# A two-layer mLSTM and short-convolution step on 8 cores: norms' sums and roots placed elsewhere in the first phase, and the last squares of each residual added up by TensorE

## The chip, the cores and the metric

One Trainium2 chip, eight cores, one launch. Each core runs the same program on its own tokens; nothing is exchanged. The metric is the device time of the slowest core in microseconds (us).

## The reference, cut to what matters

Two groups (a prompt of 1024 tokens, eight samples of eight tokens) pass through two layers. Everything is float32, D is 1024.

```python
def rmsnorm(x, g):
    x32 = x.astype(jnp.float32)
    y = x32 * lax.rsqrt(jnp.mean(x32 * x32, axis=-1, keepdims=True) + EPS) * g.astype(jnp.float32)
...
for layer in range(DEPTH):
    xn = rmsnorm(x, norm_mix[layer])
    if layer % N_MIXERS == 0:
        y, C, n, m = mlstm_mixer(xn, ...)      # q, k, v, o and gates from xn @ w_in, a scan over the tokens
    else:
        y, b = conv_mixer(xn, ...)
    x = x + y
    x = x + swiglu(rmsnorm(x, norm_ffn[layer]), w_ffn_gate_up[layer], w_ffn_down[layer])
return rmsnorm(x, norm_final), ...
```

So there are five norms of a core's own tokens, and in the first layer one more per token of the whole prompt, since keys, values and gates of all earlier tokens enter the state.

## The kernel before, in words

A core owns W = 140 columns: 8 sample tokens (RS, SAMPLE) and twice 66 prompt tokens (QA, QB). Arrays lie transposed, features on 128 partitions, in KD = 8 blocks.

Each engine has a program of its own, written out in order; the engines meet at counting semaphores. An instruction that waits holds up all that stands behind it on its engine. The order of the code is the order of the work.

**First phase (0 to 58 us).** The loop over `j` takes the prompt's eight tiles of 128 tokens. For each, SyncE loads the raw tile (`load_tile`), ScalarE writes its high half (`tile_high`, xd_hi), VectorE its low half (`tile_low`, xd_lo), and TensorE multiplies both with the key, value and gate weights (`state_tile`, by `three`: 16 matmuls high, then 8 low). Besides, each tile's tokens need a mean square: ScalarE squares the tile (`tile_squares`), VectorE sums over the eight blocks (`tile_sum`, a reduction into s_xs), TensorE sums over the partitions with a column of ones (`tile_ms`, semaphore xs_full), VectorE forms the mean (s_ms_x), and GpSimd takes the power -1/2 (s_r_x). Tiles 8 and 9 are the core's own local tokens; their roots go through `local_rms` (TensorE turns them into a row) into the row gates. `square_sums(0)`, `mean_square(0)`, `rsqrt(0)` and `rms_rows(0)` do the same for the core's own 140 columns: TensorE sums, VectorE forms the mean s_ms, GpSimd takes the root s_rc, TensorE spreads it as a row, VectorE copies it to s_rb.

**Gates (58 to 80 us).** TensorE does the eight query units (`unit(U_Q + u)`, 8 matmuls each), and behind the third of them `gate_sums`, cumulative sums of the forget gates, which needs s_lfs. That is the end of a chain: s_ms_x of all eight tiles, GpSimd's root r_x, s_zg, ScalarE's exponential and logarithm s_gf, s_lf, s_lfs. VectorE also reads ten numbers of a small table into registers (`value_load`): three each for group_of, weights_of and tile_of and one for others. They choose addresses of instructions that come after 80 us.

**The rest.** Query blocks, scores, weighted sums, values, output gates, then the feed-forward layers, the convolution and the second feed-forward. Weights come as pieces of 512 KB through a ring of seven (`piece`, s_ring), each loaded when the piece seven before it is used. Each of four residuals (`residual(n)`) adds eight units into x. VectorE adds block m (`x`), scales it (`xg`), and adds up the squares that ScalarE makes (`squares_sum` into ssq); TensorE then sums over partitions (`square_sums(n)`), two feed-forward units later for n = 1 to 3, and as the last thing but one for n = 4, when nothing else is left.

## Time and profile before

| | |
|---|---|
| median of 3 runs | 568.29 us (568.13 to 568.88) |
| the profiled execution's own time | 568.13 us |
| its span on the slowest core (core 4) | 566.3 us |
| spans of all cores | 544.2 to 566.3 us |
| TensorE busy | 544.0 us (96%) |
| VectorE, ScalarE, GpSimd busy | 205.9, 110.1, 16.4 us |
| HBM | 231 GB/s over the span |

The span runs from the first to the last instruction of one core, the time also over what lies around it. The granted clock is a share of TensorE's full speed. In the views PE is TensorE, PEld its weight load, DVE VectorE, ACT ScalarE, POOL GpSimd, SP SyncE; a trailing q is the engine's sequencer. A float32 matmul stands in the trace as two records, so `x4` can be two matmuls.

### The profile page before, as it was taken

The numbers are of one execution on the slowest core, as the hardware profiler recorded it, in microseconds if no ns is written. First come the engines' busy times: TensorE is split into PE (matmuls) and PEld (weight loads), VectorE is DVE, ScalarE is ACT, GpSimd is POOL, SyncE is SP. The second block draws the span as 40 slices with busy tenths as digits, with TensorE's granted clock in tenths as the row PEclk, the third lists the DMA queues.
The fourth block names the chain that finished last, engine by engine and source line by source line (L and its number), as shares of the span: only waits on it lengthen the run. The fifth ranks groups of instructions, "written<-read, shape, count | busy, mean of one in ns | idle before, by whom it ended". The sixth has DMA issues, their size and how long they took to land.

```text
span 566.3 us, 10337 instructions; the slowest of 8 cores (544.2 to 566.3 us)
## 1 busy us (share of the span) xinstructions
PE 544.0 (96%) x4314; PEld 533.7 (94%) x4314; DVE 205.9 (36%) x574; ACT 110.1 (19%) x239; POOL 16.4 (3%) x37
## 2 busy tenths in 40 slices
PE   2999899999999999999999999999999999999994
PEld 2989898999999989999999999999999999999994
DVE  3895455782223224322222211135342322221112
ACT  4652416642441110100000000000001100000000
POOL 0000100002000011000000000000000000000000
PEclk9999999888888888889999999999999999999999
DMA  8875379543953657977999999988999999998971
GB/s 213 273 210 201 113 194 322 198 124 94 277 180 100 199 155 211 253 222 249 271 276 279 266 267 271 278 289 260 278 283 274 295 282 277 269 282 250 281 237 42
DMA packets 37400, 131.56 MB, mean 232 GB/s; under 512 B 4334, under 2 KB 5122, under 8 KB 37098
## 3 DMA queue, kind: packets, MB, share of 16 engines
q1 hardware_dynamic: 36720, 127.81, 76.1%
q0 software_dynamic: 624, 3.09, 2.0%
q8 instruction: 35, 0.57, 0.4%
q14 instruction: 11, 0.09, 0.1%
q10 hardware_dynamic: 10, 0.00, 0.0%
HBM read 128.54 MB, written 2.34 MB: 231 GB/s over the span
## 4 chain that ended last, share of the span: by engine, by line
PE 68%; issue 23%; DVE 2%; ACT 1%; DVEq 1%; POOL 1%; POOLq 0%; ACTq 0%
PE acc L1113 43%; PE acc L1341 3%; PE acc L1142 3%; PE acc L1146 2%; PE acc L1143 2%; PE acc L1227 2%; PE acc L1283 2%; PE acc L1284 2%; PE acc L1287 2%; PE acc L1325 1%; PE acc L1308 1%; PE acc L1379 1%; PE acc L1181 1%; POOL s_rc L434 0%; DVE s_xs L689 0%
## 5 line engine op out<-in xcount | busy, mean ns | idle before, releaser
L1113 PE MATMUL acc<-s_xg,s_ring 128*128 128x140 f32 x2048 | 256.4, 288 | 0.0
L1113 PEld LDWEIGHTS acc<-s_xg,s_ring 128*128 128x128 f32 x2048 | 253.4, 195 | 1.0 <-issue 0.5
L1113 PE MATMUL acc<-s_hid,s_ring 128*128 128x140 f32 x704 | 84.2, 283 | 0.0
L1113 PEld LDWEIGHTS acc<-s_hid,s_ring 128*128 128x128 f32 x704 | 84.0, 190 | 0.0
L1038 DVE TENSOR_TENSOR s_tg<-acc,s_rb 128x140 f32<-128x140 f32 x44 | 13.3, 303 | 110.2 <-PE acc L1113 110.1
L627 ACT ACTIVATE s_sg<-s_tg 128x140 f32<-128x140 f32 x44 | 14.1, 320 | 156.9 <-DVE s_tg L1038 156.7
L1019 DVE TENSOR_TENSOR s_x<-s_x,acc 128x140 f32<-128x140 f32 x32 | 9.5, 298 | 94.6 <-PE acc L1113 94.6
L619 ACT ACTIVATE s_sq<-s_x 128x140 f32<-128x140 f32 x32 | 10.2, 320 | 155.6 <-DVE s_x L1019 155.6
L1113 PE MATMUL acc<-s_hmix,s_ring 128*128 128x140 f32 x256 | 34.0, 300 | 0.0
L1113 PEld LDWEIGHTS acc<-s_hmix,s_ring 128*128 128x128 f32 x256 | 33.8, 206 | 0.0
L684 DVE TENSOR_TENSOR s_xd_lo<-s_xd_raw,s_xd_hi 128x1024 fp32r<-128x1024 f32 x17 | 20.7, 1219 | 5.6 <-ACT s_xd_hi L479 4.8
L697 DVE TENSOR_TENSOR s_xt_lo<-s_xt_raw,s_xt_hi 128x1152 fp32r<-128x1152 f32 x8 | 10.9, 1358 | 26.8 <-ACT s_xt_hi L494 26.8
L1283 PE MATMUL acc<-s_p_halves,s_xt_hi 128*128 128x264 f32 x72 | 20.6, 317 | 0.0
L1142 PE MATMUL acc<-s_qp_hi,s_xd_hi 128*128 128x264 f32 (+1 forms) x72 | 20.2, 310 | 0.0
L1143 PE MATMUL acc<-s_qp_lo,s_xd_hi 128*128 128x264 f32 (+1 forms) x72 | 19.8, 306 | 0.0
L1284 PE MATMUL acc<-s_p_halves,s_xt_hi 128*128 128x264 f32 x72 | 19.8, 306 | 0.0
L1142 PE MATMUL acc<-s_kvw_hi,s_xd_hi 128*128 128x394 f32 x56 | 19.6, 351 | 0.0
L1143 PE MATMUL acc<-s_kvw_lo,s_xd_hi 128*128 128x394 f32 x56 | 19.1, 342 | 0.0
L1341 PE MATMUL acc<-s_pxs,s_ring 128*128 128x140 f32 x128 | 18.9, 317 | 0.0
L1341 PEld LDWEIGHTS acc<-s_pxs,s_ring 128*128 128x128 f32 x128 | 18.7, 222 | 0.1
L479 ACT ACTIVATE s_xd_hi<-s_xd_raw 128x1024 fp32r<-128x1024 f32 x16 | 16.7, 1051 | 8.0 <-PE acc L1146 6.8
L1227 PE MATMUL acc<-s_q,s_ring 128*128 128x140 f32 x128 | 16.8, 289 | 0.7 <-DVE s_qp_lo L704 0.7
(257 smaller groups left out, 529.8 us busy)
## 6 DMA issues: line engine op xcount, KB each, us to landing
s_ring<-wgu SPq DMA_DIRECT2D x88, 512.0 KB, 5.5
s_ring<-wdn SPq DMA_DIRECT2D x32, 512.0 KB, 5.6
s_ring<-wci SPq DMA_DIRECT2D x24, 512.0 KB, 5.6
s_ring<-wdn SPq DMA_DIRECT2D x16, 384.0 KB, 4.8
s_xd_raw<-xu SPq DMA_DIRECT2D x9, 512.0 KB, 4.6
s_xt_raw<-xt SPq DMA_DIRECT2D x8, 576.0 KB, 7.4
s_ring<-wq SPq DMA_DIRECT2D x8, 512.0 KB, 9.3
s_ring<-wkt SPq DMA_DIRECT2D x8, 512.0 KB, 5.2
```

Source lines behind the costliest of these rows:

```text
L479: a.activation(xd_hi[:, c % 2], xd_raw[:, slot], ACT.Copy).then_inc(s["xd_hi"], 1)
L627: a.activation(sg[:, n % 2, :], tg[:, n % 2, :], ACT.Sigmoid).then_inc(s["sg_ready"], 1)
L684: v.tensor_tensor(xd_lo[:, c % 2], xd_raw[:, slot], xd_hi[:, c % 2].bitcast(F32), ALU.subtract).then_inc(s["xd_lo"], 1)
L1038: v.tensor_tensor(tg[:, n % 2, :], place(first + 2 * j), rb[:], ALU.mult).then_inc(s["unit_free"], 1)
L1113: last = mm(place(u), ring[:, p % RING, k, :], operand[:, k0 + k, :], start=k0 + k == 0, stop=p == i["end"] - 1 and k == n - 1)
L1142: mm(out, hi[:, k, :], m_hi(k), start=k == 0, stop=False)
L1143: mm(out, hi[:, k, :], m_lo(k), start=False, stop=False)
L1146: last = mm(out, lo[:, k, :], m_hi(k), start=False, stop=k == KD - 1)
L1227: last = mm(out, ring[:, p % RING, 2 * h + e, :], q[:, 2 * h + e, :], start=e == 0, stop=e == 1)
L1283: mm(out, xt_hi[:, d % 2, u, :], p_hi[:, u].rearrange("p h n -> p (h n)"), start=u < 2, stop=False)
L1284: mm(out, xt_hi[:, d % 2, u, :], p_lo[:, u].rearrange("p h n -> p (h n)"), start=False, stop=False)
L1341: last = mm(acc[:, wv_bank[h], W * e:W * (e + 1)], ring[:, p % RING, k, :], pxs[:, k, h, :], start=k == 0, stop=k == KD - 1)
```

## The change

Four things, all a matter of order, of a split and of one sum:

1. In the first phase `square_sums(0)` goes behind tile 3 (it was behind tile 2), `rms_rows(0)` behind tile 4 (it was behind tile 3), and VectorE's `mean_square(0)` and `rms_rows(0)` go later among its tile sums.
2. Mean and root of tiles 0 to 5 are formed ahead, in instructions of their own; only tiles 6 and 7 remain for the second pair.
3. `local_rms`, `tile_ms(6)` and `tile_ms(7)` go inside the last state tile, between its 16 high and its 8 low matmuls. Six of VectorE's ten table loads go to the very start, the other four stay where they were.
4. In `residual(n)` VectorE no longer adds the squares of block 7 to ssq. TensorE sums them with two more matmuls on sq itself, and VectorE adds the squares of block 6 ahead of scaling block 7.

```diff
--- before.py
+++ after.py
@@ -434,10 +434,12 @@
                 g.tensor_tensor(rc[:], ms[:], halfneg[:, 0:2], ALU.pow).then_inc(s["rc_ready"], 1)
 
             rsqrt(0)
+            pool.wait_ge(s["msx_ready"], 1)
+            g.tensor_tensor(r_x[:, 0:6], ms_x[:, 0:6], halfneg[:, 0:6], ALU.pow).then_inc(s["rx_ready"], 1)
             pool.wait_ge(s["msl_ready"], 1)
             g.tensor_tensor(r_x[:, BLOCKS:BLOCKS + 2], ms_x[:, BLOCKS:BLOCKS + 2], halfneg[:, 0:2], ALU.pow).then_inc(s["rl_ready"], 1)
-            pool.wait_ge(s["msx_ready"], 1)
-            g.tensor_tensor(r_x[:, 0:BLOCKS], ms_x[:, 0:BLOCKS], halfneg[:, 0:BLOCKS], ALU.pow).then_inc(s["rx_ready"], 1)
+            pool.wait_ge(s["msx_ready"], 2)
+            g.tensor_tensor(r_x[:, 6:BLOCKS], ms_x[:, 6:BLOCKS], halfneg[:, 6:BLOCKS], ALU.pow).then_inc(s["rx_ready"], 1)
             pool.wait_ge(s["state_full"], 1)
             pool.dma_start(cs[:], t["state_c"]).then_inc(s["cs_ld"], 16)
             pool.wait_ge(s["xd_lo"], BLOCKS + TILES)
@@ -720,6 +722,9 @@
                 dve.wait_ge(s["p_hi"], u + 1)
                 v.tensor_tensor(p_lo[:, u], ptmp[:, u % 2], p_hi[:, u].bitcast(F32), ALU.subtract).then_inc(s["p_lo"], 1)
 
+            dve.wait_ge(s["table_ld"], 16)
+            group_of = [v.value_load(table[0:1, T_G + i:T_G + i + 1], min_val=0, max_val=1) for i in range(OPEN)]
+            weights_of = [v.value_load(table[0:1, T_O + i:T_O + i + 1], min_val=0, max_val=(OPEN - 1) * SETS + H) for i in range(OPEN)]
             dve.wait_ge(s["gains_ld"], 16)
             for k in range(2):
                 state_weights_low(k)
@@ -741,33 +746,34 @@
             dve.wait_ge(s["ones_ready"], 11)
             tile_low(4)
             tile_sum(3)
-            mean_square(0)
             tile_sum(4)
             tile_low(5)
+            mean_square(0)
             tile_sum(BLOCKS)
-            rms_rows(0)
-            link(v.tensor_tensor(xns[:], xg[:, :, 0:QUAD], rb[:, 0:QUAD].unsqueeze(1).broadcast_to([P, KD, QUAD]), ALU.mult))
             dve.wait_ge(s["gate_ld"], 16)
             v.tensor_tensor(w_gate[:], w_gate[:], gains[:, G_MIX0, :].unsqueeze(2).broadcast_to([P, KD, GW]), ALU.mult).then_inc(s["gate_ready"], 1)
             tile_sum(5)
             tile_low(6)
+            rms_rows(0)
+            link(v.tensor_tensor(xns[:], xg[:, :, 0:QUAD], rb[:, 0:QUAD].unsqueeze(1).broadcast_to([P, KD, QUAD]), ALU.mult))
             tile_sum(BLOCKS + 1)
             tile_low(7)
             tile_sum(6)
+            dve.wait_ge(s["xs_full"], 7)
+            v.tensor_scalar(ms_x[:, 0:6], acc[:, 7, 0:6], 1.0 / D, EPS, ALU.mult, ALU.add).then_inc(s["msx_ready"], 1)
+            tile_sum(7)
             dve.wait_ge(s["ident_ld"], 16)
             v.tensor_copy(pick[0:H], ident[0:H, 0:H]).then_inc(s["pick_ready"], 1)
             v.tensor_copy(pick[GF:GF + H], ident[GF:GF + H, GF:GF + H]).then_inc(s["pick_ready"], 1)
             dve.wait_ge(s["xs_full"], 8)
             v.tensor_scalar(ms_x[:, BLOCKS:BLOCKS + 2], acc[:, 2, 0:2], 1.0 / D, EPS, ALU.mult, ALU.add).then_inc(s["msl_ready"], 1)
-            tile_sum(7)
-            dve.wait_ge(s["table_ld"], 16)
-            group_of = [v.value_load(table[0:1, T_G + i:T_G + i + 1], min_val=0, max_val=1) for i in range(OPEN)]
-            weights_of = [v.value_load(table[0:1, T_O + i:T_O + i + 1], min_val=0, max_val=(OPEN - 1) * SETS + H) for i in range(OPEN)]
             tile_of = [v.value_load(table[0:1, T_T + i:T_T + i + 1], min_val=0, max_val=OPEN - 1) for i in range(OPEN)]
             others = v.value_load(table[0:1, T_B:T_B + 1], min_val=0, max_val=OPEN)
 
             R = lambda i: rows[0:H, i, :]
             parts = (RLA, RLB, RS)
+            dve.wait_ge(s["xs_full"], BLOCKS + 2)
+            v.tensor_scalar(ms_x[:, 6:BLOCKS], acc[:, 7, 6:BLOCKS], 1.0 / D, EPS, ALU.mult, ALU.add).then_inc(s["msx_ready"], 1)
             dve.wait_ge(s["rl_ready"], 1)
             v.tensor_tensor(r2_loc[:], r_x[:, BLOCKS:BLOCKS + 2], r_x[:, BLOCKS:BLOCKS + 2], ALU.mult)
             dve.wait_ge(s["rrow_full"], 1)
@@ -775,14 +781,12 @@
             step(v.tensor_copy(rows[0:GW, 7, DS:ROWS], acc[0:GW, 2, 0:2 * P]))
             dve.wait_ge(s["rowg_full"], 1)
             step(v.tensor_tensor(rows[0:GW, 0, :], acc[0:GW, 3, 0:ROWS], rows[0:GW, 7, :], ALU.mult))
-            dve.wait_ge(s["xs_full"], BLOCKS + 2)
-            v.tensor_scalar(ms_x[:, 0:BLOCKS], acc[:, 7, 0:BLOCKS], 1.0 / D, EPS, ALU.mult, ALU.add).then_inc(s["msx_ready"], 1)
             dve.wait_ge(s["rpack_ld"], 16)
             v.scalar_tensor_tensor(out=R(3), in0=R(0), scalar=b_li, in1=neg_r, op0=ALU.add, op1=ALU.add)
             step(v.tensor_scalar(R(1), rows[GF:GF + H, 0, :], b_lf, None, ALU.add))
             v.scalar_tensor_tensor(out=R(2), in0=R(1), scalar=-1.0, in1=R(1), op0=ALU.mult, op1=ALU.max).then_inc(s["row_arg"], 1)
 
-            dve.wait_ge(s["rx_ready"], 1)
+            dve.wait_ge(s["rx_ready"], 2)
             dve.wait_ge(s["cpack_ld"], 16)
             dve.wait_ge(s["kv_out"], BLOCKS)
             link(v.tensor_tensor(zg[:], kvo[:, :, DK + DVH:KVN], r_x[:, 0:BLOCKS].unsqueeze(2).broadcast_to([P, BLOCKS, GX]), ALU.mult))
@@ -1006,7 +1010,7 @@
             def squares_sum(n, m):
 
                 dve.wait_ge(s["sq_ready"], 2 + KD * (n - 1) + m + 1)
-                done = 1 + (KD - 1) * (n - 1) + m
+                done = 1 + (KD - 2) * (n - 1) + m
                 if m > 1:
                     dve.wait_ge(s["ssq_ready"], done - 1)
                 v.tensor_tensor(ssq[:], sq[:, 0, :] if m == 1 else ssq[:], sq[:, m, :], ALU.add).then_inc(s["ssq_ready"], 1)
@@ -1017,11 +1021,12 @@
                 for m in range(KD):
                     full(first + m)
                     v.tensor_tensor(x[:, m, :], x[:, m, :], place(first + m), ALU.add).then_inc(s["unit_free"], 1)
+                    if m == KD - 1:
+                        squares_sum(n, m - 1)
                     dve.wait_ge(s["unit_free"], first + m + 1)
                     v.tensor_scalar(xg[:, m, :], x[:, m, :], gains[:, gain, m:m + 1], None, ALU.mult).then_inc(s["xg_ready"], 1)
-                    if m > 1:
+                    if 1 < m < KD - 1:
                         squares_sum(n, m - 1)
-                squares_sum(n, KD - 1)
                 mean_square(n)
                 rms_rows(n)
 
@@ -1122,16 +1127,19 @@
             def square_sums(n):
                 if n:
                     pe.wait_ge(s["unit_free"], RESIDUAL[n - 1][0] + 4)
-                pe.wait_ge(s["ssq_ready"], 1 + (KD - 1) * n)
+                pe.wait_ge(s["ssq_ready"], 1 + (KD - 2) * n)
+                pe.wait_ge(s["sq_ready"], 2 + KD * n)
                 for bank, at, m in zip(norm_banks(n), (0, P), (P, W - P)):
-                    last = mm(acc[0:m, bank, 0:1], ssq[:, at:at + m], ones[:, 0:1], start=True, stop=True)
+                    last = mm(acc[0:m, bank, 0:1], ssq[:, at:at + m], ones[:, 0:1], start=True, stop=n == 0)
+                    if n:
+                        last = mm(acc[0:m, bank, 0:1], sq[:, KD - 1, at:at + m], ones[:, 0:1], start=False, stop=True)
                 last.then_inc(s["ssq_full"], 1)
 
             def rms_rows(n):
                 pe.wait_ge(s["rc_ready"], n + 1)
                 token_rows(acc[:, norm_banks(n)[0], 0:W], rc).then_inc(s["rrows_full"], 1)
 
-            def three(out, c, moving, ready=None):
+            def three(out, c, moving, ready=None, between=None):
 
                 hi, lo = xd_hi[:, c % 2], xd_lo[:, c % 2]
                 m_hi, m_lo = moving
@@ -1141,6 +1149,8 @@
                         ready(k)
                     mm(out, hi[:, k, :], m_hi(k), start=k == 0, stop=False)
                     mm(out, hi[:, k, :], m_lo(k), start=False, stop=False)
+                if between:
+                    between()
                 pe.wait_ge(s["xd_lo"], c + 1)
                 for k in range(KD):
                     last = mm(out, lo[:, k, :], m_hi(k), start=False, stop=k == KD - 1)
@@ -1162,10 +1172,10 @@
                     last = mm(out, xd_lo[:, 0, k, :], kvw_hi[:, k, :], start=False, stop=k == KD - 1)
                 last.then_inc(s["tile_full"], 1)
 
-            def state_tile(j):
+            def state_tile(j, between=None):
                 if j > 2:
                     pe.wait_ge(s["kv_out"], j - 2)
-                three(acc[:, kv_bank(j), 0:KVN], j, (lambda k: kvw_hi[:, k, :], lambda k: kvw_lo[:, k, :])).then_inc(s["tile_full"], 1)
+                three(acc[:, kv_bank(j), 0:KVN], j, (lambda k: kvw_hi[:, k, :], lambda k: kvw_lo[:, k, :]), None, between).then_inc(s["tile_full"], 1)
 
             def tile_ms(c):
                 i = squared.index(c)
@@ -1231,7 +1241,7 @@
                 pe.wait_ge(s["pick_ready"], 2)
                 pe.wait_ge(s["rows_lo"], 2)
                 pe.wait_ge(s["unit_free"], KD)
-                pe.wait_ge(s["msx_ready"], 1)
+                pe.wait_ge(s["msx_ready"], 2)
                 for h, bank in enumerate((0, 1, 2, 7)):
                     mm(acc[:, bank, 0:3 * W], pick[:, h:h + 1].to_broadcast([GW, P]), row_halves[:], start=True, stop=True).then_inc(s["bc_full"], 1)
 
@@ -1399,28 +1409,33 @@
                 if j == 0:
                     first_tile()
                     pe.wait_ge(s["ones_ready"], 11)
-                else:
+                elif j < BLOCKS - 1:
                     state_tile(j)
                 if j == 2:
                     tile_ms(0)
-                    square_sums(0)
                 if j == 3:
                     tile_ms(1)
                     tile_ms(2)
-                    pe.wait_ge(s["ident_ld"], 16)
-                    rms_rows(0)
+                    square_sums(0)
                 if j == 4:
                     tile_ms(3)
                     tile_ms(4)
+                    pe.wait_ge(s["ident_ld"], 16)
+                    rms_rows(0)
                 if j == 5:
                     row_gates()
                     tile_ms(8)
                     tile_ms(5)
                 if j == 6:
                     tile_ms(9)
-            local_rms()
-            tile_ms(6)
-            tile_ms(7)
+
+            def last_sums():
+                pe.wait_ge(s["msx_ready"], 1)
+                tile_ms(6)
+                tile_ms(7)
+                local_rms()
+
+            state_tile(BLOCKS - 1, last_sums)
             for u in range(KD):
                 if u == 0:
                     pe.wait_ge(s["rb_ready"], 1)
@@ -1428,7 +1443,7 @@
                 if u == 2:
                     pe.wait_ge(s["row_step"], 2)
                 if u == 3:
-                    pe.wait_ge(s["msx_ready"], 1)
+                    pe.wait_ge(s["msx_ready"], 2)
                 unit(U_Q + u, xg)
                 if u == 2:
                     gate_sums()
```

VectorE in the program of before, from the sum of tile 6 (s_xsq) over the local tokens' mean (s_ms_x 128x2) and the sum of tile 7 (s_hmix) to the table loads, of which one stands, and what follows them up to the mean of all eight tiles:

```order
L689 TENSOR_REDUCE s_xs<-s_xsq 128x128
L758 CAST s_pick<-s_ident 4x4
L759 CAST s_pick<-s_ident 4x4
L761 TENSOR_SCALAR s_ms_x<-acc 128x2
L689 TENSOR_REDUCE s_xs<-s_hmix 128x128
L764 TENSOR_LOAD s_table
...
L772 TENSOR_TENSOR s_r2_loc<-s_r_x 128x2
L774 COPY s_rows<-s_rb 36x8
L775 COPY s_rows<-acc 36x256
L779 TENSOR_SCALAR s_ms_x<-acc 128x8
```

In the changed program, from the same sum on; the loads left out are three:

```order
L691 TENSOR_REDUCE s_xs<-s_xsq 128x128
L763 TENSOR_SCALAR s_ms_x<-acc 128x6
L691 TENSOR_REDUCE s_xs<-s_hmix 128x128
L766 CAST s_pick<-s_ident 4x4
L767 CAST s_pick<-s_ident 4x4
L769 TENSOR_SCALAR s_ms_x<-acc 128x2
L770 TENSOR_LOAD s_table
...
L776 TENSOR_SCALAR s_ms_x<-acc 128x2
L778 TENSOR_TENSOR s_r2_loc<-s_r_x 128x2
L780 COPY s_rows<-s_rb 36x8
L781 COPY s_rows<-acc 36x256
```

The mean of six tiles stands ahead of tile 7's sum, the local mean behind it, four loads are left instead of ten, and the second mean (128x2) stands ahead of the row gates' work instead of behind it.

TensorE before, from the last high matmul of tile 7 to the gate sums; s_xs are the tiles' sums, s_r_x the local roots, s_xg with s_ring the query units:

```order
L1143 MATMUL acc<-s_kvw_lo,s_xd_hi 128x394
L1146 MATMUL acc<-s_kvw_hi,s_xd_lo 128x394 x8
L1189 MATMUL acc<-s_ident,s_r_x 36x128 x2
L1174 MATMUL acc<-s_ones,s_xs 128x1 x2
L1113 MATMUL acc<-s_xg,s_ring 128x140 x24
L1195 MATMUL acc<-s_lfs,s_cpack 128x81
```

And in the changed program:

```order
L1151 MATMUL acc<-s_kvw_lo,s_xd_hi 128x394
L1184 MATMUL acc<-s_ones,s_xs 128x1 x2
L1199 MATMUL acc<-s_ident,s_r_x 36x128 x2
L1156 MATMUL acc<-s_kvw_hi,s_xd_lo 128x394 x8
L1118 MATMUL acc<-s_xg,s_ring 128x140 x24
L1205 MATMUL acc<-s_lfs,s_cpack 128x81
```

The four small matmuls stand ahead of the eight low ones instead of between the tile and the query units.

VectorE at the end of the last residual, before: s_x is the sum, s_xg its scaled copy, s_ssq the squares' sum, s_ms the mean.

```order
L1019 TENSOR_TENSOR s_x<-s_x,acc 128x140
L1021 TENSOR_SCALAR s_xg<-s_x,s_gains 128x140
L1012 TENSOR_TENSOR s_ssq<-s_ssq,s_sq 128x140 x2
L647 TENSOR_SCALAR s_ms<-acc 128x1
L647 TENSOR_SCALAR s_ms<-acc 12x1
```

And in the changed program:

```order
L1023 TENSOR_TENSOR s_x<-s_x,acc 128x140
L1016 TENSOR_TENSOR s_ssq<-s_ssq,s_sq 128x140
L1027 TENSOR_SCALAR s_xg<-s_x,s_gains 128x140
L649 TENSOR_SCALAR s_ms<-acc 128x1
L649 TENSOR_SCALAR s_ms<-acc 12x1
```

Between the last addition to x and the mean there is one addition of squares instead of two, and it stands ahead of the scaling.

## Rows read from the trace of the kernel before

**Rows 1.** Cores of the kernel before: span, mean granted clock
```profile
core 3: 544.2 us, clock 0.994
...
core 4: 566.3 us, clock 0.942
...
core 5: 566.1 us, clock 0.939
```

**Rows 2.** Waits, TensorE of core 4: total, times, longest
```profile
PE acc L1195 <- DVE s_lfs L797: 2.5, 1, 2.5
```

**Rows 3.** Timeline, TensorE, 27 to 35 us: start, us, instruction [idle before it]
```profile
27.54 0.51 PE L1127 MATMUL acc<-s_ones,s_ssq 128*128 128x1 f32 x4 [0.40 <-DVE s_ssq L739]
...
27.98 0.45 PE L1142 MATMUL acc<-s_kvw_hi,s_xd_hi 128*128 128x394 f32 x1
...
32.40 0.50 PE L1174 MATMUL acc<-s_ones,s_xs 128*128 128x1 f32 x4
...
34.23 0.29 PE L1119 MATMUL acc<-s_ident,s_rc 128*128 128x128 f32 x1 [1.33 <-POOL s_rc L434]
```

**Rows 4.** Timeline, VectorE and GpSimd, 33 to 37 us
```profile
33.21 1.95 DVE L689 TENSOR_REDUCE s_xs<-s_xsq 128x128 f32<-128x1024 f32 x1
...
35.09 1.20 DVE L684 TENSOR_TENSOR s_xd_lo<-s_xd_raw,s_xd_hi 128x1024 fp32r<-128x1024 f32 x1
...
33.36 0.72 POOL L434 TENSOR_TENSOR s_rc<-s_ms,s_halfneg 128x2 f32<-128x2 f32 x1 [13.84 <-DVE s_ms L647]
```

**Rows 5.** Timeline, TensorE, 56 to 80 us
```profile
56.05 1.61 PE L1146 MATMUL acc<-s_kvw_hi,s_xd_lo 128*128 128x394 f32 x8
...
57.50 0.38 PE L1189 MATMUL acc<-s_ident,s_r_x 128*36 128x128 f32 x2
...
58.08 5.97 PE L1113 MATMUL acc<-s_xg,s_ring 128*128 128x140 f32 x48
...
66.59 0.42 PE L1195 MATMUL acc<-s_lfs,s_cpack 128*128 128x81 f32 x2 [2.54 <-DVE s_lfs L797]
...
68.59 5.73 PE L1113 MATMUL acc<-s_xg,s_ring 128*128 128x140 f32 x32
...
76.25 4.02 PE L1113 MATMUL acc<-s_xg,s_ring 128*128 128x140 f32 x32
```

**Rows 6.** Windows of 2 us, core 4: busy of PE, PEld, DVE, ACT, POOL, granted clock, DMA
```profile
70.00:72.00 2.00, 2.00 (x11) 2.00 (x10) 0.00 (x0) 0.00 (x0) 0.00 (x0) 0.50 0.00 0
```

**Rows 7.** Timeline, VectorE, 7 to 67 us
```profile
7.77 1.17 DVE L678 SCALAR_TENSOR_TENSOR s_kvw_lo<-s_kvw_raw,s_gains,s_kvw_hi 128x394 fp32r<-128x394 f32 x2 [7.77 <-ACT s_kvw_hi L514]
...
60.16 0.16 DVE L772 TENSOR_TENSOR s_r_loc<-s_r_x 128x2 f32<-128x2 f32 x1 [4.73 <-issue]
...
63.30 0.24 DVE L788 TENSOR_TENSOR s_zg<-s_kvo,s_r_x 128x80 f32<-128x80 f32 x1 [0.72 <-POOL s_r_x L440]
...
66.25 0.19 DVE L797 TENSOR_TENSOR s_lfs<-s_lf,s_cpack 128x40 f32<-128x40 f32 x1
```

**Rows 8.** Tile s_table: its loads, ns min/median/max, first and last start us
```profile
L1397 PEldq TENSOR_LOAD <-s_table x3: 306/310/491, 2.0 to 3.5; - x3
...
L764 DVEq TENSOR_LOAD <-s_table x3: 311/314/555, 53.3 to 54.8; - x3
```

**Rows 9.** Timeline, ScalarE, 45 us
```profile
45.62 1.06 ACT L479 ACTIVATE s_xd_hi<-s_xd_raw 128x1024 fp32r<-128x1024 f32 x1 [1.13 <-DMA s_xd_raw<-xd]
```

**Rows 10.** Windows of 20 us, core 4, columns as in rows 6
```profile
220.00:240.00 20.00, 20.00 (x141) 20.00 (x141) 5.05 (x20) 2.24 (x7) 1.52 (x2) 0.81 0.96 262
...
260.00:280.00 20.00, 20.00 (x171) 20.00 (x170) 5.15 (x20) 1.60 (x5) 0.00 (x0) 1.00 0.86 269
```

**Rows 11.** Timeline, all engines, 558 to 561 us, the last residual
```profile
558.25 0.30 DVE L1019 TENSOR_TENSOR s_x<-s_x,acc 128x140 f32<-128x140 f32 x1 [4.40 <-PE acc L1113]
...
558.58 0.32 ACT L619 ACTIVATE s_sq<-s_x 128x140 f32<-128x140 f32 x1 [4.92 <-DVE s_x L1019]
...
559.64 0.48 PE L1127 MATMUL acc<-s_ones,s_ssq 128*128 128x1 f32 x4 [1.43 <-DVE s_ssq L1012]
...
560.16 0.21 DVE L647 TENSOR_SCALAR s_ms<-acc 128x1 f32<-128x1 f32 x2 [0.67 <-PE acc L1127]
```

**Rows 12.** Timeline, TensorE, 435 us, the third norm's sums
```profile
435.12 0.41 PE L1127 MATMUL acc<-s_ones,s_ssq 128*128 128x1 f32 x4
```

## The prediction

> **What bounds the kernel now.** The page comes first: TensorE is busy for 544.0 us of a span of 566.3, so only its idle time, its clock and its own instructions can move the end. The view of the cores comes next: core 4 ends last, with a mean granted clock of 0.942, core 5 close behind, and core 3 ends 22 us earlier at 0.994 [rows 1]. The waits of TensorE on core 4 name what it stood still for once the first weights were there; the largest is 2.5 us for s_lfs, ahead of the gate sums [rows 2]. The timeline places the others: 0.40 us for the squares' sum at 27 us and 1.33 us for the root at 34 us [rows 3], and 1.43 us at the very end [rows 11]. Last, the windows of 2 us show what the long wait costs on top: from about 68.5 us the granted clock is 0.50 (1.2 instead of 2.4 GHz) [rows 6]. The 32 records from 68.59 us are busy for 5.73 us, the 32 from 76.25 us, at full clock, for 4.02 [rows 5]. That is 1.7 us lost behind the wait of 2.54. Behind the wait of 1.33 us records went on at full pace.
>
> **Edit 1, the own columns' norm.** Before, TensorE met square_sums(0) right behind tile 2, at 27.14 us, and stood for 0.40 us. Now tile 3 comes in between (4.42 us, from 27.98 to 32.40), and the sum, ready at 27.5, is no longer waited for. Gain 0.40 us.
>
> The root: TensorE now reaches rms_rows(0) at 27.14 + 4.42 (tile 3) + 0.37 (two tile sums) + 0.44 (the squares' sums, 27.54 to 27.98) + 4.42 (tile 4) + 0.37 = 37.16 us [rows 3]. The 0.37 is what is left of the 0.58 between 57.50 and 58.08 if the two turned roots take 0.22 [rows 5], an estimate. The mean: before, it stood between two tile sums just ahead of 33.21 us, and GpSimd started at 33.36. Now a tile sum (1.88 us from 33.21 to 35.09) and a low half (1.13) stand ahead of it, so it comes 3.0 us later, GpSimd at 36.4, root ready at 37.1 [rows 4]. TensorE then waits about 0.1 us. Gain 1.33 - 0.1 = 1.23 us. Bounds: 0.8 (GpSimd to TensorE takes another 0.4) and 1.33.
>
> What lies behind these on VectorE: the low half of tile 5 is now ready at 36.1 us, and TensorE wants it at 37.5. The low half of tile 7 hangs on its transfer: ScalarE waited for it until 45.62 us [rows 9]. That doesn't move, and TensorE wants it at 51.4, so it stays covered. The query units thus start at 58.08 - 1.63 = 56.45 us.
>
> **Edit 2, means, loads and roots for the gates.** In the trace VectorE did nothing for 4.73 us before 60.16 us, for no releaser that shows ("issue") [rows 7]. The rows of the table loads explain it: the first was issued at 53.3 us, while the sum of tile 7 still ran [rows 8], and ten of them fill the time to 60.16, 0.69 us each. Everything to s_lfs follows from there: s_zg at 63.30, the last s_lfs at 66.25 [rows 7], TensorE at 66.59 [rows 5].
>
> After the change VectorE does: low half of tile 7 at 46.7 us, 1.13; sum of tile 6, 1.95; mean; sum of tile 7, 1.95; two picks and the local mean, 0.4: 52.2 us. Four loads are 4 x 0.69 = 2.8, so 55.0 us at the latest; they can start while the last sum runs, as they did before. TensorE does its 16 high matmuls until 56.05 - 1.63 = 54.42 [rows 5] and then the sums of tiles 6 and 7, to 54.8. The second mean is at 55.0 and its root at 55.9 (GpSimd took 0.72 us for two columns [rows 4]). The local root lies ahead of all this, the row is turned at 55.0 to 55.2. From s_r2_loc to s_zg was 3.14 us, of which 0.72 was the wait for the root of eight columns, now ready, and 0.1 the mean: 2.3 remain, so s_zg is at 57.5 us. The last tile ends at 56.5 us, so ScalarE has copied it out by then. From s_zg to TensorE's start was 66.59 - 63.30 = 3.29, so the gate sums could start at 60.8. TensorE arrives at 56.45 + 5.97 = 62.4. Slack 1.6 us: the wait of 2.54 us goes as a whole, and with it the half clock, 1.7 us more. What would be late next is s_ex behind the gate sums; 1.6 us of slack stand before that too.
>
> The six loads moved to the start: TensorE loads from the same table from 2.0 us on [rows 8], so it has landed by then. Six loads end at about 6.2 us. VectorE's first work started at 7.77, on ScalarE [rows 7]. Cost nothing, covered by the wait for weights, with 1.6 us to spare; without this cover they would cost 4.1 us.
>
> **Edit 3, the sums inside the last tile.** The same four small matmuls, 0.58 us, in another place. Cost nothing by themselves. They wait for sums and roots ready before 54.4; if the local root were late, the eight low matmuls and the query units would stand behind it. The mean has TensorE's sum by 51.4 and VectorE at 52.2, the root takes 0.7: 53.1. Spare 1.3 us.
>
> **Edit 4, residuals.** The last one: before, addition to x at 558.25, scaling, two additions of squares, TensorE at 559.64 [rows 11]. Now one addition of squares ahead of the scaling, ready by 558.9; ScalarE's square runs from 558.58 to 558.90, so TensorE starts at about 559.05: 0.59 us earlier. But it does four matmuls instead of two. Two (four records) cost 0.41 us [rows 12] to 0.44 [rows 3]. Net gain 0.18; bounds 0 and 0.4 (the new matmuls at half that price). For n = 1 to 3 nothing waited there (the sums stand two units behind the residual), so the two added matmuls are pure cost: 3 x 0.40 = 1.2 us, bounds 0.6 and 1.3. Scaling of block 7 comes 0.2 to 0.3 us later, but the following unit wants that block only at its eighth matmul, some 1.7 us in; nothing.
>
> **Sum.** -0.40 - 1.23 - 2.54 - 1.7 - 0.18 + 1.2 = -4.85 us on core 4, against the profiled 568.13: 563.3. That execution lies 0.16 below the median of the runs, which leaves 563.3 to 563.4. Cores 0, 1 and 5 lose the same waits, so the order of the cores stays.
>
> **A third clock level.** In the windows core 4 is granted 0.81 from about 97 to 257 us; two of them stand in the rows. Between 220 and 240 us it does 141 matmul records, between 260 and 280 us 171 at 1.00 [rows 10]: 0.17 us lost per us of it. Core 3 never shows it, which is its 22 us. I take the stretch as equally long after the change. If it stays at the same clock time while the work moves up by 5.8 us, it covers a little more of the feed-forward: 0 to +1 us. The Trainium skill, "TensorE: Matmul & The Clock Gate", Part 1, says that a peak-current limiter takes a whole die to 13/16 once three of its cores run dense matmuls, and holds it while the load lasts. The level agrees with 0.81; that it holds doesn't, as core 4 came back to 1.00 under load.
>
> **Rivals.**
> - *A new wait at the gate sums* (0.10). If VectorE's chain is over 1.6 us later than worked out (loads that can't overlap, a slower root), TensorE waits there again, and the clock may halve: 2.5 to 4.2 us of the gain go, 565.5 to 567.5. For it speaks that the chain has six hand-overs between engines; against it, that each duration is a row.
> - *Nothing gained* (0.06). The work moves up into 80 to 100 us, where weights, tiles and slices load at once, and waits there for transfers: 567.5 to 568.8. Against it: TensorE's waits before name no transfer.
> - *The 0.81 level stays away* on the cores that had it: core 3's span, 544, less 5 us: about 541 (0.07). The three runs of before lie within 0.8 us, so it was in all of them.
> - *The 0.81 level lasts longer* (0.06), the slower side. Without the lull at 64 to 72 us TensorE works denser. At 0.17 us per us, 29 us more of it eat the gain, 36 us more make the kernel slower than 569.4; held to the end it would be about 50 us more. The rule above would have it so; the trace so far doesn't.
> - *The forecast*: 0.71.
>
> **How the numbers follow.** The bounds of the forecast are 561.8 (cheap matmuls, all else as summed) to 565 (root late, 1 us at the 0.81 level, costs high). To hold 8 in 10 the range takes in most of the first rival: 560.9 to 566.8. About 0.2% (1.1 us) is what a measurement of this kernel tells from no change. Faster: forecast, first rival nearly whole, no limiter: 0.87. Same: 0.07. Slower: 0.06.
>
> **What would show it.** No wait above 0.3 us on TensorE between 25 and 80 us, query units from about 56.5 us, gate sums at 62.4, a granted clock of 1.00 in every window from 56 to 90 us, TensorE at the last squares' sums 0.8 us after VectorE began the last addition to x (before 1.39), four matmuls there in 0.8 us, and no ten loads behind tile 7. Wrong would be a wait ahead of the gate sums, a clock of 0.50 anywhere, VectorE's first work on the weights later than 7.8 us, or a stretch at 0.81 of another length than about 160 us.

## The result and the profile after

| | runs, us | median |
|---|---|---|
| kernel before | 568.13, 568.29, 568.88, 567.95 | 568.21 |
| changed kernel | 545.01, 543.29, 542.11, 558.83 | 544.15 |

The ratio is 0.957 (95% interval 0.951 to 0.963), and 544.15 us lies far below the predicted 560.9 to 566.8. The ratio misleads without this: in the profiled run of before four cores were granted 0.81 for a long stretch (the other three took the same 568 us; their clocks are not on record), and of the changed kernel only the last run had such cores. The experiments below have runs of both kernels without that level; there the ratio is 0.985, about 8 us and not 24.

The view of the cores of the changed kernel, which answers to [rows 1]: no core lost 20 us, and the slowest is 3.8 us behind core 0.

```profile
core 0: 539.4 us, clock 0.996
...
core 3: 543.2 us, clock 0.993
```

TensorE's waits on core 3, the slowest (total, times, longest), as far as they matter here. The wait for s_lfs of [rows 2] is gone, and so is the one for the squares' sum at 27 us; L1124 is the root (1.3 in two waits, of which 1.1 is the last norm), L1133 the last squares. New on this core is the first row shown: a piece of wout that had not landed.

```profile
PE acc L1118 <- DMA s_ring<-wout: 2.0, 1, 2.0
...
PE acc L1124 <- POOL s_rc L434: 1.3, 2, 1.1
...
PE acc L1133 <- ACT s_sq L621: 0.8, 1, 0.8
```

TensorE's timeline on the same core, which answers to [rows 3] and [rows 5]. The squares' sums stand behind two tile sums with no wait, the root is waited for 0.19 us, the four small matmuls stand ahead of the last tile's low half. The query units start at 55.45 us and the gate sums at 61.16, without idle time before them. These are about a microsecond ahead of the forecast's 56.45 and 62.4 because core 3 began its tiles earlier than core 4 of before; counted from tile 2's sum (25.89 here, 26.86 there), the units start 29.56 us later (forecast 29.59), and the gate sums 5.71 after them (forecast 5.97). The last row is the first matmul on the spread maxima (s_mx), used below as the end of the stretch.

```profile
30.83 0.49 PE L1133 MATMUL acc<-s_ones,s_ssq 128*128 128x1 f32 x4
...
36.38 0.29 PE L1124 MATMUL acc<-s_ident,s_rc 128*128 128x128 f32 x1 [0.19 <-POOL s_rc L434]
...
53.42 0.50 PE L1184 MATMUL acc<-s_ones,s_xs 128*128 128x1 f32 x4
...
53.78 0.38 PE L1199 MATMUL acc<-s_ident,s_r_x 128*36 128x128 f32 x2
...
53.92 1.69 PE L1156 MATMUL acc<-s_kvw_hi,s_xd_lo 128*128 128x394 f32 x8
...
55.45 5.88 PE L1118 MATMUL acc<-s_xg,s_ring 128*128 128x140 f32 x48
...
61.16 0.34 PE L1205 MATMUL acc<-s_lfs,s_cpack 128*128 128x81 f32 x2
...
63.09 4.06 PE L1118 MATMUL acc<-s_xg,s_ring 128*128 128x140 f32 x32
...
73.02 0.39 PE L1222 MATMUL acc<-s_mx,s_ones 1*128 1x9 f32 x2
```

GpSimd and VectorE, which answer to [rows 7]: the roots of six tiles are taken at 47.7, VectorE goes on at 54.15 where it had been 60.16, and the last s_lfs starts at 59.38 and ends at 59.58, 1.6 us before TensorE wants it.

```profile
47.72 1.33 POOL L438 TENSOR_TENSOR s_r_x<-s_ms_x,s_halfneg 128x6 f32<-128x6 f32 x1 [11.49 <-DVE s_ms_x L763]
...
54.15 0.16 DVE L778 TENSOR_TENSOR s_r_loc<-s_r_x 128x2 f32<-128x2 f32 x1
...
54.20 0.69 POOL L442 TENSOR_TENSOR s_r_x<-s_ms_x,s_halfneg 128x2 f32<-128x2 f32 x1 [2.65 <-DVE s_ms_x L776]
...
56.45 0.22 DVE L792 TENSOR_TENSOR s_zg<-s_kvo,s_r_x 128x80 f32<-128x80 f32 x1
...
59.38 0.20 DVE L801 TENSOR_TENSOR s_lfs<-s_lf,s_cpack 128x40 f32<-128x40 f32 x1
```

The table loads, which answer to [rows 8] (first and last start at the end): six end before 6 us, four run from 50.6 us on. They do not run beside the last tile sum, as the forecast allowed for: that sum ends at 49.55, and VectorE then waits 0.81 us for TensorE at the local mean (50.62). They are done before 53 us all the same, and VectorE waits for TensorE's last sums until 53.96.

```profile
L727 DVEq TENSOR_LOAD <-s_table x3: 310/310/318, 4.2 to 5.4; - x3
...
L770 DVEq TENSOR_LOAD <-s_table x3: 304/305/310, 50.6 to 51.9; - x3
```

The granted clock (third number from the right), against [rows 6]: 1.00 from 64 to 72 us. From 214 to 220 us it is 0.72; that is a half clock behind the new wait for wout.

```profile
64.00:72.00 8.00, 8.00 (x70) 7.96 (x69) 3.81 (x8) 0.00 (x0) 0.00 (x0) 1.00 0.78 213
...
214.00:220.00 6.00, 5.24 (x30) 5.24 (x30) 1.19 (x5) 0.37 (x2) 0.00 (x0) 0.72 0.89 277
```

The end, against [rows 11]: TensorE starts 0.80 us after the last addition to x began (before 1.39), the mean follows 0.79 later (before 0.52). Net that is 0.32 us at the end, where 0.18 was summed.

```profile
535.56 0.30 DVE L1023 TENSOR_TENSOR s_x<-s_x,acc 128x140 f32<-128x140 f32 x1 [4.40 <-PE acc L1118]
...
536.36 0.35 PE L1133 MATMUL acc<-s_ones,s_ssq 128*128 128x1 f32 x2 [0.83 <-ACT s_sq L621]
...
537.15 0.21 DVE L649 TENSOR_SCALAR s_ms<-acc 128x1 f32<-128x1 f32 x2 [0.88 <-PE acc L1135]
```

### The profile page after: what moved, and what is told of

Same layout as the page of the kernel before. It is cut to its first block, busy times and chain, and to the rows that moved or that the text cites. A ratio compares the mean times of both kernels' runs of the same rounds, so it can differ in the third digit from the quotient of the medians.

```text
span 543.2 us, 10365 instructions; the slowest of 8 cores (539.3 to 543.2 us)
## 1 busy us (share of the span) xinstructions
PE 524.2 (97%) x4330; PEld 514.9 (95%) x4330; DVE 204.0 (38%) x571; ACT 111.0 (20%) x239; POOL 16.6 (3%) x38
## 4 chain that ended last, share of the span: by engine, by line
PE 65%; issue 24%; DMA 2%; DVE 2%; ACT 2%; POOL 0%; DVEq 0%; POOLq 0%
PE acc L1118 42%; PE acc L1351 3%; PE acc L1156 2%; PE acc L1150 2%; DMA s_ring<-wout 2%; PE acc L1151 2%; PE acc L1293 2%; PE acc L1297 2%; PE acc L1294 2%; PE acc L1237 2%; PE acc L1335 1%; DVE s_xs L691 1%; PE acc L1191 1%; PE acc L1318 1%; PE acc L1389 1%
## 5 line engine op out<-in xcount | busy, mean ns | idle before, releaser
L1118 PE MATMUL acc<-s_xg,s_ring 128*128 128x140 f32 x2048 | 249.0, 283 | 0.1
L1118 PEld LDWEIGHTS acc<-s_xg,s_ring 128*128 128x128 f32 x2048 | 245.9, 190 | 1.4 <-issue 0.4
L1118 PE MATMUL acc<-s_hmix,s_ring 128*128 128x140 f32 x256 | 32.8, 292 | 2.0 <-DMA s_ring<-wout 2.0
L1118 PEld LDWEIGHTS acc<-s_hmix,s_ring 128*128 128x128 f32 x256 | 32.4, 198 | 2.2 <-DMA s_ring<-wout 2.2
L1150 PE MATMUL acc<-s_qp_hi,s_xd_hi 128*128 128x264 f32 (+1 forms) x72 | 18.7, 292 | 0.4 <-DVE s_qp_lo L706 0.4
L1293 PE MATMUL acc<-s_p_halves,s_xt_hi 128*128 128x264 f32 x72 | 18.5, 294 | 0.0
L1151 PE MATMUL acc<-s_qp_lo,s_xd_hi 128*128 128x264 f32 (+1 forms) x72 | 18.4, 287 | 0.0
L1294 PE MATMUL acc<-s_p_halves,s_xt_hi 128*128 128x264 f32 x72 | 17.8, 284 | 0.0
L1237 PEld LDWEIGHTS acc<-s_q,s_ring 128*128 128x128 f32 x128 | 15.6, 190 | 1.3 <-issue 1.2
L1351 PE MATMUL acc<-s_pxs,s_ring 128*128 128x140 f32 x128 | 15.7, 283 | 0.0
```

The costliest lines, as they stand in the source:

```text
L1118: last = mm(place(u), ring[:, p % RING, k, :], operand[:, k0 + k, :], start=k0 + k == 0, stop=p == i["end"] - 1 and k == n - 1)
L1150: mm(out, hi[:, k, :], m_hi(k), start=k == 0, stop=False)
L1151: mm(out, hi[:, k, :], m_lo(k), start=False, stop=False)
L1237: last = mm(out, ring[:, p % RING, 2 * h + e, :], q[:, 2 * h + e, :], start=e == 0, stop=e == 1)
L1293: mm(out, xt_hi[:, d % 2, u, :], p_hi[:, u].rearrange("p h n -> p (h n)"), start=u < 2, stop=False)
L1294: mm(out, xt_hi[:, d % 2, u, :], p_lo[:, u].rearrange("p h n -> p (h n)"), start=False, stop=False)
```

## The experiments

Sixteen experiments in four groups, each group on one chip with its own runs of the kernel before. Since single cores lose different amounts from run to run, two numbers stand for each kernel: the median of the runs in which no core is granted 0.81, and the mean span of all cores with a mean clock over 0.97 (undisturbed, below), which is steadier (its spread from core to core is 1.0 to 2.4 us, over 26 to 142 cores).

| chip | kernel | 0.81 seen in | median without it | mean core |
|---|---|---|---|---|
| 9 | before | 0 of 15 | 552.03 | 546.84 |
| 9 | loads_only | 0 of 4 | 545.39 | 541.39 |
| 9 | norm_only | 0 of 10 | 550.01 | 544.52 |
| 9 | gates_only | 1 of 4 | 544.48 | 541.17 |
| 9 | lull7 | 0 of 6 | 548.07 | 543.73 |
| 7 | before | 7 of 11 | 553.40 | 547.08 |
| 7 | before_again | 5 of 6 | 551.16 | 546.54 |
| 7 | after_again | 6 of 7 | 542.82 | 540.00 |
| 7 | no_residual | 4 of 7 | 541.63 | 538.86 |
| 7 | residual_only | 5 of 6 | 553.13 | 547.54 |
| 10 | before | 6 of 11 | 550.24 | 546.66 |
| 10 | after_third | 0 of 6 | 543.30 | 539.73 |
| 10 | last_only | 2 of 6 | 542.90 | 538.90 |
| 10 | loads_norm | 0 of 6 | 542.27 | 539.37 |
| 10 | lull8 | 6 of 6 | none | 543.24 |
| 5 | before | 15 of 23 | 551.10 | 546.78 |
| 5 | before_3rd | 7 of 12 | 550.82 | 546.43 |
| 5 | after_4th | 1 of 6 | 542.81 | 539.50 |
| 5 | lull8_2 | 5 of 12 | 548.46 | 544.12 |
| 5 | no_residual_2 | 2 of 6 | 543.06 | 538.83 |

### loads_only: six table loads moved, nothing else

```diff
+            dve.wait_ge(s["table_ld"], 16)
+            group_of = [v.value_load(table[0:1, T_G + i:T_G + i + 1], min_val=0, max_val=1) for i in range(OPEN)]
+            weights_of = [v.value_load(table[0:1, T_O + i:T_O + i + 1], min_val=0, max_val=(OPEN - 1) * SETS + H) for i in range(OPEN)]
             dve.wait_ge(s["gains_ld"], 16)
...
             tile_sum(7)
-            dve.wait_ge(s["table_ld"], 16)
-            group_of = [v.value_load(table[0:1, T_G + i:T_G + i + 1], min_val=0, max_val=1) for i in range(OPEN)]
-            weights_of = [v.value_load(table[0:1, T_O + i:T_O + i + 1], min_val=0, max_val=(OPEN - 1) * SETS + H) for i in range(OPEN)]
```

> The kernel before with one edit: six of VectorE's ten table loads moved from behind the sum of tile 7 to the start. The four left end at about 56.1 instead of 60.16 us, so the row gates' chain starts when TensorE has turned the local roots (57.9) and summed tiles 6 and 7 (58.1): about 2.1 us earlier. Both theories expect a wait at the gate sums of about 0.4 us instead of 2.54 and no half clock behind it, which is 3.8 us. Theory A (the lull at the gate sums with its half clock is what brings the 0.81 level some 25 us later, where cores return to full clock nearly together): no core shows 0.81, time about 568.2 - 3.8 - 22 = 542 to 545. Theory B (the 0.81 level has nothing to do with the lull and comes by chance of chip or of the cores' starts): 0.81 on four cores as before, time about 564.4.

The mean core fell by 5.45 us, the time by 6.6 (ratio 0.987, 0.983 to 0.991), with a wait of 0.2 us left at the gate sums. But the kernel before, on this chip, took 552 us and never showed 0.81 in 15 runs. So the lull doesn't bring the level by itself: theory A as put falls. In the profile the stretch from the query units to the gate sums is 2.3 us shorter than in the later profile of the kernel before (6.20 against 8.52), and the one from there to the spread maxima 2.9 us (11.94 against 14.84): the wait and its half clock.

### norm_only: edit 1 alone

```diff
             tile_sum(3)
-            mean_square(0)
             tile_sum(4)
             tile_low(5)
+            mean_square(0)
...
                 if j == 3:
                     tile_ms(1)
                     tile_ms(2)
-                    pe.wait_ge(s["ident_ld"], 16)
-                    rms_rows(0)
+                    square_sums(0)
```

> The kernel before with edit 1 alone (own columns' squares' sum behind tile 3, root row behind tile 4). The waits of 0.40 and 1.33 us shrink to 0 and 0.2; the wait at the gate sums and its half clock stay, as they follow VectorE's loads behind tile 7: VectorE there is unchanged by TensorE being 1.6 us earlier, or TensorE's gain moves into the gate wait. If VectorE's chain hangs on tile 7's transfer and not on TensorE, the gate wait grows by up to 1.6 us to 4.1 and the gain is 0. Theory A: lull stays, so 0.81 stays: 566.6 to 568.3. Theory B: the same as before too, 566.6 to 568.3, or by chance 22 us less. Theory C (the earlier waits of 0.40 and 1.33 us matter for the 0.81 level): 22 us less, 545.

Mean core -2.3 us, ratio 0.997 (0.994 to 1.000). The gate wait stayed at 2.5 to 2.6, so VectorE's chain moved along with TensorE and the gain of 1.6 came through.

### gates_only: edits 2 and 3, without 1 and 4

Its edit is the change's diff without the moved norm and without the residual's part; against the changed kernel it reads:

```diff
             tile_sum(3)
+            mean_square(0)
             tile_sum(4)
             tile_low(5)
-            mean_square(0)
...
-                    last = mm(acc[0:m, bank, 0:1], ssq[:, at:at + m], ones[:, 0:1], start=True, stop=n == 0)
-                    if n:
-                        last = mm(acc[0:m, bank, 0:1], sq[:, KD - 1, at:at + m], ones[:, 0:1], start=False, stop=True)
+                    last = mm(acc[0:m, bank, 0:1], ssq[:, at:at + m], ones[:, 0:1], start=True, stop=True)
```

> The changed kernel with edits 1 and 4 undone, so edits 2 and 3 on the kernel before: split means, early loads, sums inside the last tile. Wait at the gate sums gone (2.54) and half clock gone (1.7): 4.2 us. Theory A: no 0.81 level in most runs, 541 to 545. Theory B: 0.81 on four cores, 564.0. Theory C: 564.0.

Mean core -5.67 us, only 0.2 more than the six loads alone. In the profile no wait is left at the gate sums, which is worth 0.56 us from the query units to the spread maxima (17.58 against 18.14 in loads_only); but two cores wait 1.9 and 2.8 us for a piece of wout later on.

### lull7: the changed kernel with a wait put back

```diff
             others = v.value_load(table[0:1, T_B:T_B + 1], min_val=0, max_val=OPEN)
+            for _ in range(7):
+                v.value_load(table[0:1, T_B:T_B + 1], min_val=0, max_val=OPEN)
```

> The changed kernel with seven more table loads (4.8 us of VectorE's sequencer, their values unused) behind the four that are left there. In the changed kernel s_lfs was ready 1.6 us before TensorE came; now TensorE should wait 2.5 to 3 us at the gate sums, and the clock go to 0.50 for 3 to 7 us, as before the change. Theory A: the 0.81 level is back on two or four cores, about 160 us long from 90 to 95 us on: 563 to 568. Theory B and C: 544.2 + 2.7 + 1.7 = 548.6, no 0.81 level in most runs.

The wait came out at 1.8 us, not the expected 2.5 to 3, and three of eight cores in the profile halved their clock behind it. The median of 548.07 is 4 to 5 us above the changed kernel's on other chips (none of its runs are on this one); no core showed 0.81.

### before_again and after_again: both kernels, undisturbed

No edit: the kernel before and the changed kernel as they are.

> The kernel before, unchanged, for a profile in which no core is granted 0.81, as in the runs of before of the last four experiments (median 552.03 us). Theory A' (the 0.81 level is a disturbance that comes and goes with chip and moment, whatever the kernel): no 0.81 here, time 550 to 553, ratio 1.000. The rest of the 8 us between 552 and 544 should show on the slowest core: TensorE waits 2.54 at the gate sums on every core, but the half clock behind it is 3.4 us long on some and 6.8 on others, and behind the wait of 1.33 us at 34 us some cores have one of 3.4 us too; the slowest core is one that drew the long ones, 3.4 + 1.7 us lost instead of the 1.7 of the sum. Theory D (the sum missed a wait of the full-clock state, such as a transfer): a wait on TensorE in this profile that the changed kernel hasn't, of 1 us or more.

> The changed kernel, unchanged, beside the kernel before on one chip, more rounds. Theory A': 543 to 545 us beside 551 to 553, a ratio of 0.985 to 0.987, so 7 to 8.5 us and not 24. If the removal of the lull itself kept the 0.81 level away, the kernel before would show it here in at least some runs and this one in none.

On this chip both show the 0.81 level, the kernel before in 12 of 17 runs and the changed one in 6 of 7, mostly at 563 to 569 and at 561 to 564 us. One run of before_again had none, and it was profiled. Two of its cores, the second among the slowest:

```profile
core 1: 547.6 us, clock 0.992
...
core 3: 549.3 us, clock 0.986
```

Core 3 there, from the query units over the gate sums to the spread maxima: 15.25 us from 68.50 to 83.75.

```profile
59.97 5.97 PE L1113 MATMUL acc<-s_xg,s_ring 128*128 128x140 f32 x48
...
68.50 0.42 PE L1195 MATMUL acc<-s_lfs,s_cpack 128*128 128x81 f32 x2 [2.57 <-DVE s_lfs L797]
...
83.75 0.38 PE L1212 MATMUL acc<-s_mx,s_ones 1*128 1x9 f32 x2
```

On core 1 the same work takes 13.60 us:

```profile
66.06 0.42 PE L1195 MATMUL acc<-s_lfs,s_cpack 128*128 128x81 f32 x2 [2.57 <-DVE s_lfs L797]
...
79.66 0.38 PE L1212 MATMUL acc<-s_mx,s_ones 1*128 1x9 f32 x2
```

In the changed kernel it takes 11.86 on every core. The waits are equal (2.57 us on both cores); what differs is how long the clock stays at 0.50. Core 3's windows show it at 68 to 77 us, and a second one at 35 to 39 us, behind the wait of 1.33 us for the root:

```profile
35.00:39.00 4.00, 4.00 (x15) 4.00 (x15) 3.97 (x5) 1.41 (x2) 0.00 (x0) 0.57 1.06 293
...
68.00:77.00 9.00, 8.50 (x45) 8.53 (x46) 4.78 (x17) 3.27 (x4) 0.00 (x0) 0.62 0.22 62
```

Cut at four places, the mean over eight cores of the two profiles (us):

| stretch | before_again | after_again |
|---|---|---|
| tile 2's sum to query units | 31.60 (31.2 on six cores, 32.75 on two) | 29.55 |
| to gate sums | 8.52 | 5.72 |
| to spread maxima | 14.84 (15.25 on six cores, 13.60 on two) | 11.86 |
| to the end | 465.91 | 466.75 |

### no_residual and residual_only: the last edit taken off, and alone

The same lines, out of the changed kernel in the first, into the kernel before in the second (shown so):

```diff
-                pe.wait_ge(s["ssq_ready"], 1 + (KD - 1) * n)
+                pe.wait_ge(s["ssq_ready"], 1 + (KD - 2) * n)
+                pe.wait_ge(s["sq_ready"], 2 + KD * n)
...
+                    if m == KD - 1:
+                        squares_sum(n, m - 1)
                     dve.wait_ge(s["unit_free"], first + m + 1)
...
-                squares_sum(n, KD - 1)
```

> The changed kernel with edit 4 undone: VectorE adds the squares of block 7 again. By the sum of the prediction it gains 1.2 us (six matmuls less behind the first three residuals) and loses 0.18 at the end: 1.0 us faster than the changed kernel. If the six added matmuls hide behind transfers, as in the full-clock state TensorE waits for a piece of wout for up to 2 us, it is 0.2 us slower.

> The kernel before with edit 4 alone. By the sum: 1.0 us slower than before (1.2 for six matmuls, 0.18 back at the end). If they are hidden: 0.2 us faster. The half clock's draw on the slowest core blurs both by about a microsecond, so its profile counts as much as its time: four matmuls behind each residual, and at the end TensorE at the sums about 0.8 us after the last addition to x began instead of 1.39.

Without edit 4 the mean core is 1.14 us faster on this chip and 0.67 on the later one; alone it costs 0.6 over the two kernels of before (547.54 against 546.9). The summed 1.0 was right in sign and about right in size. The version without it has the faster mean core on both chips; in the median of the slowest core it is ahead on the first (541.63 against a single run of 542.82) and not on the second (543.06 against 542.81). The profile of residual_only also shows the 0.81 level at its plainest: it comes on pairs of cores, 2 and 3, 4 and 5,

```profile
core 1: 548.1 us, clock 0.991
...
core 2: 567.3 us, clock 0.938
...
core 4: 562.6 us, clock 0.942
...
core 7: 546.5 us, clock 0.991
```

and on cores 4 and 5 it began at 38 us, well before the gates, and ended at about 198. So on these two the lull at the gate sums cannot have set it off:

```profile
40.00:60.00 20.00, 20.00 (x127) 19.49 (x126) 8.87 (x9) 5.11 (x7) 0.70 (x1) 0.81 0.47 163
```

Both cores, slowed to 0.81, reach the gate sums late and wait there for only 0.71 and 0.75 us, and yet their clock falls to 0.50 behind it, between 68 and 74 us:

```profile
67.64 0.48 PE L1199 MATMUL acc<-s_lfs,s_cpack 128*128 128x81 f32 x2 [0.71 <-DVE s_lfs L797]
```

### after_third, last_only, loads_norm, lull8

after_third is the changed kernel, loads_norm is the kernel before with the diffs of loads_only and norm_only together, lull8 has `range(8)` where lull7 has `range(7)`. In last_only the two extra matmuls are used for the last residual alone; against no_residual:

```diff
-                pe.wait_ge(s["ssq_ready"], 1 + (KD - 1) * n)
+                pe.wait_ge(s["ssq_ready"], 1 + (KD - 1) * n - (n == 4))
+                if n == 4:
+                    pe.wait_ge(s["sq_ready"], 2 + KD * n)
...
+                    if n == 4:
+                        last = mm(acc[0:m, bank, 0:1], sq[:, KD - 1, at:at + m], ones[:, 0:1], start=False, stop=True)
```

> The changed kernel once more, as the measure for the three others on this chip. Theory A' (the 0.81 level comes with chip and moment, whatever the kernel; what the change removes is the waits and the half clock behind them): cores that keep to 1.00 and 0.50 have a mean span near 540.0 us, against 546.8 of the kernel before, and the runs without the 0.81 level take 542 to 545 us.

> The changed kernel with edit 4 kept for the last residual alone; the first three add up on VectorE as before. It has the end's gain (TensorE starts 0.59 us earlier there, two more matmuls 0.3) without the cost in the middle (3 x 0.35). Expected mean span of undisturbed cores: 0.2 to 0.3 us under that without edit 4 at all (538.9), so 538.6, and 1.3 under the changed kernel. If the price of the six matmuls were hidden, it would equal the changed kernel.

Mean core of last_only 538.90, 0.8 less than the changed kernel, where 1.3 was expected; against no edit 4 at all (538.86, another chip) no difference that can be told.

> The kernel before with edit 1 and with the six loads moved, nothing else: no split means, no sums inside the last tile, no edit 4. Alone the two gave 2.3 and 5.45 us on the mean core. If they add, 546.8 - 7.8 = 539.0 us on the mean core, the same within 0.3 as the kernel without edit 4 (538.9), and splitting and moving into the tile were worth almost nothing. If the split is needed once TensorE comes 1.6 us earlier (VectorE's chain then hangs on the last transfer), a wait of up to 1.9 us at the gate sums shows, and with it the half clock on some cores: 541 to 543.

They add: 539.37 against the 539.0 of the sum, 542.27 us, 0.4 us ahead of the changed kernel on the mean core. Core 0 in its profile:

```profile
54.74 5.97 PE L1113 MATMUL acc<-s_xg,s_ring 128*128 128x140 f32 x48
...
60.94 0.42 PE L1195 MATMUL acc<-s_lfs,s_cpack 128*128 128x81 f32 x2 [0.23 <-DVE s_lfs L797]
...
72.87 0.39 PE L1212 MATMUL acc<-s_mx,s_ones 1*128 1x9 f32 x2
```

A wait of 0.23 us is left at the gate sums, and 11.93 us follow, so no half clock. From query units to spread maxima it takes 18.14 us on the mean of eight cores, the kernel without edit 4 takes 17.58: split means and sums inside the tile are worth 0.56 us.

> The changed kernel with eight more table loads where seven gave a wait of 1.8 us at the gate sums and a half clock on three cores of eight. The wait should be 2.5 us, as in the kernel before. If the wait and the half clock behind it explain the gain, every core shows 3.4 or 6.8 us at 0.50 and the mean core is 540.0 + 2.8 + 3.0 = 545.8, the slowest 547.5 to 549. If the half clock hangs on something else in the old order (GpSimd, the sums between tile and units), fewer cores show it, mean 543 to 544. The 0.81 level should be as frequent as in the others of this call.

All six runs had the 0.81 level, so its time says nothing; the undisturbed cores have a mean of 543.24. The expectation missed: the wait was 2.30 us and not 2.5, two of the eight cores in the profile had no half clock behind it, and the mean fell short of 545.8. In the later repetition (544.12 against 539.50 of the changed kernel there) the lull brings back 4.6 us, of the 5.8 us that the wait and its half clock take in before_again. The half clock does follow a wait put back by other means, then. Whether it comes less often because the wait is 0.24 us shorter, or because something else in the old order matters too, is not shown.

### The count: before_3rd, after_4th, lull8_2, no_residual_2

Each is an unchanged repetition of the kernel that its name says. What stood open ahead of these four: whether the change makes the 0.81 level rarer, or whether it only comes with chip and moment.

> The kernel before, unchanged, for a count of runs with the 0.81 level. Chance theory: the share of runs with it is the same in all four kernels of this call. Lull theory: it is in most runs here and in few of the two without the lull. Undisturbed cores: mean span 546.8 us in both.

> The changed kernel, unchanged, for the same count. Chance theory: as many runs with the 0.81 level as in the kernel before. Lull theory: at most one of six. Undisturbed cores: mean span 540 us in both.

> The changed kernel with the lull put back by eight table loads, unchanged. Chance theory: the same share as in the changed kernel. Lull theory: the 0.81 level in most of the runs.

> The changed kernel without edit 4, unchanged; no lull. Chance theory: the same share as in the others. Lull theory: at most one of six. Undisturbed cores: mean span 538.9 us, 1.1 less than the changed kernel.

Runs with the level, with the lull against without it: 27 of 47 against 3 of 12 on this chip (5); on the others 12 of 17 against 2 of 18 (chip 10), 17 of 23 against 10 of 14 (chip 7), 0 of 31 against 1 of 8 (chip 9). Neither theory holds everywhere: on chip 10 the level is clearly rarer without the lull, on chip 5 it seems so, though so few runs could show that by chance, on chip 7 it isn't, and on chip 9 it hardly occurs. What sets it off stays open.

In lull8_2 the wait was again 2.30 us, and seven of eight cores halved their clock behind it: core 0 had the long stretch (15.25 us from gate sums to maxima), core 2 had none (11.94):

```profile
63.92 0.42 PE L1207 MATMUL acc<-s_lfs,s_cpack 128*128 128x81 f32 x2 [2.30 <-DVE s_lfs L803]
...
79.17 0.39 PE L1224 MATMUL acc<-s_mx,s_ones 1*128 1x9 f32 x2
```

```profile
63.92 0.42 PE L1207 MATMUL acc<-s_lfs,s_cpack 128*128 128x81 f32 x2 [2.30 <-DVE s_lfs L803]
...
75.86 0.39 PE L1224 MATMUL acc<-s_mx,s_ones 1*128 1x9 f32 x2
```

## Why the prediction was wrong

**Step by step.** The waits were summed right, the half clock was not. On profiles without the 0.81 level, before_again against after_again:

| step | summed | measured |
|---|---|---|
| edit 1, two waits | 1.63 | 1.65 (31.2 to 29.55) |
| wait at the gate sums | 2.54 | 2.80 (8.52 to 5.72, with the restart) |
| half clock behind it | 1.7 | 1.74 on two cores, 3.39 on six, mean 2.98 |
| half clock at 34 us | not counted | 1.5 on two cores of eight, mean 0.4 |
| edit 4, middle and end | +1.0 | +0.7 to 1.1 |
| mean core | -4.85 | -7.0 |

The stretches up to the query units and to the gate sums, the slack of 1.6 us, the hidden early loads and the 0.80 us at the end came as said; the root's wait came out at 0.19 us instead of 0.1.

**Where it failed.** First, the step "I take the stretch as equally long after the change". The 0.81 level was read from one profile, taken to be in all three runs of before since their times agree, and made part of the kernel; it was given 0.07 to stay away. It is no property of the kernel before: on chip 9 that kernel ran 15 times without it at 552 us. With the base at 550 to 553 instead of 568 the medians without the level differ by 7 to 10.6 us, by chip, instead of 24. The other 13 to 17 us are the level, which the four runs of the changed kernel mostly escaped. Whether that was chance or in part the change's doing stays open: on chip 10 the level came less often without the lull, on chip 7 it did not.

Second, the term of 1.7 us for the half clock. It was taken from core 4 of the profile, which had the short one. Core 5 beside it, in the same trace, had the long one, 15.24 us from the gate sums to the spread maxima against 13.61 on core 4, so the sentence that cores 0, 1 and 5 "lose the same waits" misses a difference of 1.6 us between them:

```profile
64.47 0.42 PE L1195 MATMUL acc<-s_lfs,s_cpack 128*128 128x81 f32 x2 [2.57 <-DVE s_lfs L797]
...
79.71 0.39 PE L1212 MATMUL acc<-s_mx,s_ones 1*128 1x9 f32 x2
```

Likewise "records went on at full pace" behind the wait of 1.33 us was true of core 4 only: cores 6 and 7 of that trace lost 1.5 us there. Time is that of the slowest of eight cores. Each core loses 1.7 or 3.4 us at the gates and now and then 1.5 at 34 us, and in all three profiles of the kernel before the slowest core without the 0.81 level had lost both, 4.9 us. With 4.9 in place of 1.7 the same sum gives -8.05 instead of -4.85 us, inside the measured -7 to -10.6 of the slowest core; the mean core fell by 7.0.

Third, and small: the sum has no wait for transfers, and the rival that had one ("nothing gained") placed it at 80 to 100 us. It came at about 215 us: a piece of wout is late on some cores, by up to 1.2 us in the kernel before (4 of 24 cores in three profiles) and by up to 3.7 in the changed one (13 of 32 in four). From the spread maxima to the end the changed kernel's four profiles are 1.4 us longer than those of before, and 0.9 on the cores without such a wait; so it gives back about half a microsecond on the mean core, and more on the slowest. Core 5 of after_third, with 3.65 us and a half clock behind it, ended 3 us after every other core:

```profile
216.45 2.79 PE L1118 MATMUL acc<-s_hmix,s_ring 128*128 128x140 f32 x16 [3.65 <-DMA s_ring<-wout]
```

**The level and the skill's rule.** In the three profiles that show the level, pairs of cores had 0.81 while their neighbours on the die stood at 1.00 (before, lull8, residual_only), and each of these twelve cores came back to 1.00 after about 160 us, with matmuls running on. A few runs had it for nearly the whole span, to go by the mean clock: in one of after_again, at 633.47 us, two cores had 0.814 and 0.815; the kernel before reached 0.847 at the lowest, at 613.68 us. The Trainium skill, "TensorE: Matmul & The Clock Gate", Part 1, has a whole die go to 13/16 once three of its cores run dense matmuls, and stay there while the load lasts. The height agrees with 0.81; that a whole die takes part and that it lasts do not hold in these profiles, though in the longest runs, that one among them, all four cores of a die had low clocks (0.813 to 0.837).

## What to carry to other kernels

Before a trace of many cores is summed, look at every core's clock: what some cores have and their equals haven't isn't the kernel's, and a baseline taken in it makes any change look like something else. A wait of 2.5 us on TensorE cost here its length and then 1.7 or 3.4 us of half clock, and on eight cores one pays the longest draw; removing the wait gains that. And ask what in a many-part change does the work: here six register loads and one reordering give all but about half a microsecond of it, and the fourth part costs 0.7 to 1.1 us.

## What the runs showed of the hardware

- The half clock comes in steps: on TensorE 1.74 or 3.39 us lost (3.4 or 6.8 us at 0.50), nothing between, on the cores read. Behind 2.54 us of waiting all 38 cores read had one of them, behind 2.30 us 13 of 16, behind 1.8 three of eight, behind 1.33 none to two of eight, behind 0.23 none. On two cores that were already at 0.81 a wait of 0.7 us was enough (residual_only).
- The level of 0.81 comes on pairs of cores (0 and 1, 2 and 3, ...), both at once within 0.5 us. In the three profiles that have it, it began at about 38, 76 and 97 us, lasted about 160 us each time, and cost some 16 to 20 us.
- A load from a table into one of VectorE's registers takes 0.69 us of its sequencer, and ten of them took 6.9 us in a row. The first three ran beside a tile sum; the 4.73 us that VectorE then stood still are all that the profile shows of them, booked as "issue".
